# A hybrid encoder layer on eight cores: five transfers of attention key and value weights issued from GpSimd

## The chip, the cores and the metric

The kernel runs on the 8 cores of one Trainium2 chip. Each core has TensorE (PE, matmuls), VectorE (DVE), ScalarE (ACT), GpSimd (POOL) and SyncE (SP), and 16 DMA engines of its own. SyncE, ScalarE and GpSimd can issue transfers. The metric is the device time in microseconds of the slowest core; lower is better. A profile is one execution, recorded by the hardware profiler, and shown for the slowest of its cores.

## What is computed

One layer over 1024 tokens of width 1024, in float32. The combined input projection comes first; its columns go to two groups of heads:

```python
rq, rk, rv, rg, aq, ak, av = jnp.split(x @ w_in, IN_SPLITS, axis=-1)
y_ret = retention(rq, rk, rv, rg, pos)                 # 4 heads, chunks of 64, state carried over chunks
y_att = sliding_window_sink_attention(aq, ak, av, sinks, pos)   # 8 query heads, 2 key/value heads
h = layer_norm(ALPHA * x + jnp.concatenate([y_ret, y_att], -1) @ w_out)
h = layer_norm(ALPHA * h + conv_ffn(h, w_up, conv_w, conv_b, w_down))
out = h + sigmoid(h @ w_ple_gate) * (p @ w_ple_proj)
```

Each core computes 128 tokens of the output. It holds a window of 256 tokens for the keys and values near its own, and goes over the tokens ahead of them for the state of the retention.

## The kernel before, in words

Every engine has its own list of instructions, written out by hand in the order in which they run; they wait for each other on semaphores. The weights come in units of 1 MB (128 partitions x 8 KB), which go to 14 slots in SBUF; SyncE loads them in the order of the list `UNITS`, and waits for the last use of what was in the slot (`load`, L335 to L340).

Three units lead: `rk` (weights of the retention's keys), `xw` (the window of the input) and `akv` (weights of the attention's keys, 128 columns, and of its values, 128 columns). For each of the 8 tiles k of the contraction, TensorE needs a part of 128 KB of each of the three. So each of these units is cut along k into five pieces, at `LEAD_CUTS = (0, 1, 2, 4, 6, 8)`: pieces 0 and 1 have 128 KB (rows of 1 KB), pieces 2, 3 and 4 have 256 KB (rows of 2 KB) and serve two k each. Each piece is one DMA of 128 rows, with a semaphore of its own (`lead_tile`, `lead_part`, `lead_in`).

In the lead phase TensorE runs over k. Ahead of k it waits for the pieces of rk and xw, does the retention's keys (L421, two matmuls of 256 columns), then waits for the piece of akv and does the attention's keys (L426) and values (L430):

```python
for k in range(NK):
    lead_piece("rk", k)
    lead_piece("xw", k)
    ...
    lead_piece("akv", k)
```

Ahead of it stand 8 matmuls for warming up (L407), which wait for GpSimd's first memset (`ones_rms`). Behind it TensorE projects rq, aq, rg, rv (L388, L394), computes the attention's scores (L460, L465), the retention's keys of the tokens ahead (L381 to L383), turns the attention's probabilities (L487), and goes on to the state, the output projection, the feed-forward part (L680, L689 to L698) and the gate.

The other engines at the start: SyncE issues the pieces of rk, between them two of akv (pieces 1 and 3), the positions `posi` and the angle constants `cst_a`, then rq and the other units. ScalarE issues the pieces of xw and, between them, pieces 0, 2 and 4 of akv. GpSimd fills seven tiles by memset, each of which adds one to the semaphore `filled`. VectorE waits for `posi` and `cst_a`, computes angles, and rotates keys and queries. The tile of angles is followed on VectorE by a wait for all seven fills. Later ScalarE and VectorE split the tiles xT (tokens ahead) into two parts each for TensorE's matmuls (`x_hi`, L1004).

Of the kernel before, what the change touches and what calls it, by code (L numbers as in the profile page):

```python
# [73 lines left out]
LEAD_CUTS = (0, 1, 2, 4, 6, NK)  # L74
# [23 lines left out]
def build(nc, lead, xw, x_units, w_units, cst_a_in, cst_q_in, cst_b_in, small_in, pos_in, conv_in, ln2, pT_in, out):  # L98
# [3 lines left out]
    with ctx:  # L102
# [15 lines left out]
        def sem(name):  # L118
            return ctx.enter_context(nc.semaphore(name))
# [117 lines left out]
        def before(u):  # L237

            return next((v for v in reversed(UNITS[:UNITS.index(u)]) if SLOT[v] == SLOT[u]), None)
# [12 lines left out]
        lead_in = {u: [sem(f"{u}_in{j}") for j in range(len(LEAD_CUTS) - 1)] for u in ("rk", "xw", "akv")}  # L252
# [47 lines left out]
        def lead_tile(u, j):  # L300
            a, b = LEAD_CUTS[j:j + 2]
            return slots[SLOT[u]][:, a * WIN:b * WIN]

        def lead_part(u, j):

            a, b = LEAD_CUTS[j:j + 2]
            flat, at = (xw, 0) if u == "xw" else (lead, LEAD.index(u) * P * UNIT)
            return flat[at + a * P * WIN:at + b * P * WIN].rearrange("(p c) -> p c", p=P)
# [8 lines left out]
        def last_use(u):  # L317

            kind = u.rstrip("0123456789")
            j = int(u[len(kind):] or 0)  # L320
            return {"rk": (pre_proj, PRE_T), "rk_hi": (pre_proj, PRE_T), "xw": (l_x, 1),
                    "akv": (proj_v, 1), "rq": (proj_rq, 1), "aq": (proj_aq, j + 1), "rg": (proj_rg, j + 1),
                    "rv": (st_done, 1), "kx": (st_done, 1),
                    "xT": (pre_proj, 2 * j + 2),
                    "x": (kx_done, FLAT_READ[j % 4]), "x0_hi": (kx_done, FLAT_READ[0]), "x1_hi": (kx_done, FLAT_READ[1]),
                    "x2_hi": (kx_done, FLAT_READ[2]),
                    "out": (o_done, (1, 2, 2, 3)[j % 4]),
                    "up": (u_done, 2 * j + 2), "down": (down_lo_s, 2 * j + 2)}[kind]
# [3 lines left out]
        @block.sync  # L332
        def _(sp):
            def load(u):
                if before(u):  # L335

                    sp.wait_ge(*last_use(before(u)))
                src = x_units[PREVIOUS.index(u)] if u in PREVIOUS else w_units[SHARED.index(u)]
                size = UNIT // 2 if u == "x3" else UNIT
                sp.dma_start(slots[SLOT[u]][:, 0:size], src[:, 0:size]).then_inc(unit_in[SLOT[u]], 16)  # L340

            for j in range(len(LEAD_CUTS) - 1):
                sp.dma_start(lead_tile("rk", j), lead_part("rk", j)).then_inc(lead_in["rk"][j], 16)
                if j % 2:
                    sp.dma_start(lead_tile("akv", j), lead_part("akv", j)).then_inc(lead_in["akv"][j], 16)
                if j == 2:
                    sp.dma_start(posi[:, :], pos_in).then_inc(pos_s, 16)
                    sp.dma_start(cst_a[:, :], cst_a_in).then_inc(cst_a_s, 16)
            load("rq")
            sp.dma_start(cst_b[:, 0:B_IDENT], cst_q_in).then_inc(cst_q_s, 16)  # L350
            for u in ("aq0", "aq1", "rg0", "rg1"):
                load(u)
            sp.dma_start(small[:, :], small_in).then_inc(small_s, 16)
            sp.dma_start(cst_b[:, B_IDENT:B_END], cst_b_in).then_inc(cst_b_s, 16)
            for u in UNITS[UNITS.index("rv0"):UNITS.index("kx")]:
                if u not in OTHERS:
                    load(u)
            sp.dma_start(pT[:, :, :], pT_in).then_inc(pT_s, 16)
            sp.dma_start(conv[:, :, :], conv_in).then_inc(conv_s, 16)
            for u in UNITS[UNITS.index("out3"):]:  # L360
                if u == f"up{NF // 2}":

                    sp.wait_ge(o_done, 3)
                    sp.dma_start(gains[:, :, :], ln2).then_inc(gains_s, 16)
                load(u)
            sp.wait_ge(l_var, 1)
            sp.wait_ge(l_h, Z_LAST.start)
            sp.wait_ge(l_h_last, 1)
            sp.dma_start(ple_w[:, :], w_units[SHARED.index("ple")]).then_inc(ple_s, 16)
            for n, cols in enumerate(PIECES):  # L370
                sp.wait_ge(gt_add, n + 1)
                sp.dma_start(out[:, cols], o[:, cols]).then_inc(out_s, 16)
            sp.wait_ge(out_s, 16 * len(PIECES))
# [419 lines left out]
        def _(act):  # L793
# [9 lines left out]

            for j in range(len(LEAD_CUTS) - 1):
                act.dma_start(lead_tile("xw", j), lead_part("xw", j)).then_inc(lead_in["xw"][j], 16)
                if j % 2 == 0:
                    act.dma_start(lead_tile("akv", j), lead_part("akv", j)).then_inc(lead_in["akv"][j], 16)

            act.wait_ge(filled, 1)
            copy(newton[:, 0:P], ones_rms[:, :])  # L810
# [604 lines left out]
        @block.gpsimd  # L1415
        def _(pool):
            G = nc.gpsimd
            fills = [(ones_rms[:, :], 1.0 / RET_V), (akT[:, :, :], 0.0), (rqT[:, :, :, :], 0.0),
                     (ones_ln[:, :], 1.0 / MODEL), (minus_half[:, :], -0.5),
                     (eps_rms[:, :], RMS_EPS), (eps_ln[:, :], LN_EPS)]  # L1420
            for dst, value in fills:
                G.memset(dst, value).then_inc(filled, 1)
            pool.wait_ge(filled, FILLS)
            pool.wait_ge(cst_b_s, 16)
            G.tensor_scalar(alpha_ident[:, :], ident, ALPHA, None, ALU.mult).then_inc(alpha_s, 1)
            pool.wait_ge(alpha_s, 1)


            def split_lo(dst, src, hi):

                return G.tensor_tensor(dst, src, hi.bitcast(fp32), ALU.subtract)

            def unit_lo(u, hi):
                return split_lo(parts[SLOT[u]][:, :], slots[SLOT[u]][:, :], hi)

            pool.wait_ge(v_s, 1)
            G.tensor_copy(v_even[0:CHUNK, :], av[0:CHUNK, 1, :]).then_inc(v_even_s, 1)
            G.tensor_copy(v_even[CHUNK:P, :], av[CHUNK:P, 0, :]).then_inc(v_even_s, 1)  # L1440
            pool.wait_ge(v_even_s, 2)

            pool.wait_ge(n_var, 1)
            G.tensor_tensor(rstd2[:, :], var2[:, :], minus_half[:, :], ALU.pow).then_inc(n_rstd, 1)
# [113 lines left out]
```

## Time and profile before

| | us |
|---|---|
| median of 3 runs | 251.39 (251.34 to 251.48) |
| the profiled execution | 252.0 |
| span of its slowest core (core 2) | 250.5 |
| spans of the eight cores | 248.1 to 250.5 |

The span goes from the first to the last instruction of a core; the time of an execution is 1.5 us longer here. In rows of the timeline the columns are the start, the duration, engine, line and operation, what is written from what, and in brackets the idle time ahead with what ended it. "xN" merges N instructions that follow each other. SPq and ACTq are the issues of transfers: their duration is that of the issue, not of the transfer.

### The profile page before, as it was taken

The page shows a single profiled execution, that of the slowest core. Times are in us where ns is not written, and L with a number is a line of the kernel's source. Part 1 is how long each engine was busy: PE and PEld are TensorE (multiplying, and loading weights), DVE is VectorE, ACT ScalarE, POOL GpSimd, SP SyncE. Part 2 cuts the span into 40 slices and gives each one's busy share as a digit, 9 for nine tenths or more (in the row PEclk, how much of TensorE's full clock was granted, in tenths as well). Part 3 has the DMA queues.
Part 4 walks back from the last instruction along what each step waited for, and adds up shares of the span by engine and source line. Part 5 has one row for each costly group of instructions (what it writes and reads, how often), then busy time and mean ns, then how long its engine had stood idle before and what let it go on. Part 6 is the DMA issues. An engine that isn't in the chain of part 4 may idle for free.

```text
span 250.5 us, 5448 instructions; the slowest of 8 cores (248.1 to 250.5 us)
## 1 busy us (share of the span) xinstructions
PE 242.5 (97%) x1876; PEld 227.3 (91%) x1876; DVE 175.7 (70%) x373; ACT 106.0 (42%) x216; POOL 3.9 (2%) x15
## 2 busy tenths in 40 slices
PE   7899999999999999999999999999999999997994
PEld 7689999799989999999999999999999999995794
DVE  0089895789799695365887677778778568877722
ACT  0232312599441138305745445644564255351231
POOL 2000020000000000000000000000000000000000
PEclk9999999999999999999999999999999999999998
DMA  4999999993479999998589999999999999900002
GB/s 125 268 335 325 340 343 338 326 326 130 123 200 258 290 313 315 335 339 305 175 233 264 276 290 330 331 331 330 334 324 336 327 334 323 319 24 3 1 0 84
DMA packets 12218, 64.52 MB, mean 258 GB/s; under 512 B 1696, under 2 KB 3360, under 8 KB 5024
## 3 DMA queue, kind: packets, MB, share of 16 engines
q1 hardware_dynamic: 10656, 62.08, 78.1%
q10 hardware_dynamic: 1536, 2.10, 2.7%
q8 instruction: 15, 0.25, 0.4%
q14 instruction: 11, 0.09, 0.2%
HBM read 63.25 MB, written 0.52 MB: 255 GB/s over the span
## 4 chain that ended last, share of the span: by engine, by line
PE 72%; DMA 14%; DVE 6%; issue 3%; SPq 1%; ACT 1%; DVEq 0%; ACTq 0%
PE bank L680 19%; DMA slot<-w_units 10%; PE bank L388 7%; PE bank L614 6%; PE bank L381 5%; PE bank L382 5%; PE bank L383 5%; DMA slot<-lead 4%; PE bank L394 3%; PE bank L689 2%; PE bank L698 2%; PE bank L691 2%; PE bank L767 2%; PE bank L760 2%; PE bank L761 2%
## 5 line engine op out<-in xcount | busy, mean ns | idle before, releaser
L680 PEld LDWEIGHTS bank<-hT,slot 128*128 128x128 f32 x672 | 78.5, 190 | 2.2 <-issue 0.4
L680 PE MATMUL bank<-hT,slot 128*128 128x130 f32 x672 | 78.8, 275 | 0.2 <-ACT hT L941 0.2
L1339 DVE SCALAR_TENSOR_TENSOR conv_ab<-bank,conv,conv_ab 128x128 f32<-128x128 f32 x84 | 29.3, 349 | 18.0 <-ACT conv_ab L961 13.6
L1004 DVE TENSOR_TENSOR down_lo<-slot,down_hi 128x1024 fp32r<-128x1024 f32 x22 | 26.8, 1216 | 0.1
L798 ACT ACTIVATE down_hi<-slot 128x1024 fp32r<-128x1024 f32 x22 | 23.0, 1048 | 7.2 <-DMA slot<-w_units 7.2
L961 ACT ACTIVATE conv_ab<-bank,conv 128x128 f32<-128x128 f32 x42 | 19.0, 451 | 11.5 <-PE bank L680 11.5
L798 ACT ACTIVATE part<-slot 128x512 fp32r<-128x512 f32 (+2 forms) x21 | 18.6, 884 | 8.5 <-DMA slot<-lead 8.5
L1004 DVE TENSOR_TENSOR part<-slot,part 128x512 fp32r<-128x512 f32 (+2 forms) x21 | 21.1, 1015 | 0.0
L973 ACT ACTIVATE conv_ab<-conv_ab 128x128 f32<-128x128 f32 x22 | 6.8, 310 | 33.2 <-DVE conv_ab L1339 33.2
L689 PE MATMUL bank<-down_hi,g_hi 128*128 128x512 f32 x44 | 19.1, 435 | 1.6 <-DVE g_hi L1355 1.6
L388 PE MATMUL bank<-slot,slot 128*128 128x130 f32 x160 | 18.0, 275 | 0.0
L388 PEld LDWEIGHTS bank<-slot,slot 128*128 128x128 f32 x160 | 17.9, 191 | 0.0
L691 PE MATMUL bank<-down_lo,g_hi 128*128 128x512 f32 x44 | 17.2, 391 | 0.0
L614 PE MATMUL bank<-mixT,slot 128*128 128x130 f32 x128 | 15.1, 276 | 0.0
L614 PEld LDWEIGHTS bank<-mixT,slot 128*128 128x128 f32 x128 | 14.7, 191 | 0.2 <-issue 0.2
L698 PE MATMUL bank<-down_hi,g_lo 128*128 128x512 f32 x44 | 14.1, 397 | 0.0
L381 PE MATMUL bank<-k_hi,part 128*128 128x256 f32 x48 | 13.6, 283 | 0.0
L382 PE MATMUL bank<-k_lo,part 128*128 128x256 f32 x48 | 13.6, 283 | 0.0
L383 PE MATMUL bank<-k_hi,part 128*128 128x256 f32 x48 | 13.5, 281 | 0.0
L383 PE MATMUL bank<-part,part 128*128 128x256 f32 x48 | 13.5, 281 | 0.0
L689 PEld LDWEIGHTS bank<-down_hi,g_hi 128*128 128x128 f32 x44 | 8.3, 188 | 2.9 <-issue 2.0
L1215 DVE TENSOR_REDUCE w_sums<-slot 128x8 f32<-128x2048 f32 x4 | 9.0, 2282 | 2.2 <-DMA slot<-w_units 2.2
(229 smaller groups left out, 406.8 us busy)
## 6 DMA issues: line engine op xcount, KB each, us to landing
slot<-w_units SPq DMA_DIRECT2D x48, 1024.0 KB, 12.1
slot<-x_units SPq DMA_DIRECT2D x6, 1024.0 KB, 30.2
slot<-lead SPq DMA_DIRECT2D x4, 256.0 KB, 10.1
gains<-ln SPq DMA_DIRECT2D x1, 1024.0 KB, 10.7
ple_w<-w_units SPq DMA_DIRECT2D x1, 1024.0 KB, 12.6
slot<-xw ACTq DMA_DIRECT2D x3, 256.0 KB, 9.5
slot<-lead ACTq DMA_DIRECT2D x2, 256.0 KB, 9.9
slot<-x_units SPq DMA_DIRECT2D x1, 512.0 KB, 3.8
```

The source lines that it names most:

```text
L381: mm(dst, a_hi, b_hi, start=first, stop=False)
L382: mm(dst, a_hi, b_lo, start=False, stop=False)
L383: return mm(dst, a_lo, b_hi, start=False, stop=last)
L388: last = mm(dst, w(k), x(k), start=k == 0, stop=k == NK - 1)
L614: ins = mm(bank(OUT_BANK[n])[:, i * QW:(i + 1) * QW], w[:, k, (m % 2) * P:(m % 2 + 1) * P], mixT[:, k, :], start=first and k == heads[0] a ...
L680: last = mm(dst, w[:, part, k, :], x[:, k, :], start=k == 0, stop=k == NK - 1)
L689: mm(bank(D_BANK[half]), g_hi[:, f % 4, :], down_hi[:, f % 3, cols], start=False, stop=False, skip_group_check=True)
L691: mm(bank(D_BANK[half]), g_hi[:, f % 4, :], down_lo[:, f % 3, cols], start=False, stop=False, skip_group_check=True)
L698: return mm(bank(D_BANK[half]), g_lo[:, f % 4, :], down_hi[:, f % 3, cols], start=False, stop=f == NF - 1, skip_group_check=True)
L798: return A(dst, src, ACT.Copy)
L1004: return V.tensor_tensor(dst, src, hi.bitcast(fp32), ALU.subtract)
L1339: last = V.scalar_tensor_tensor(out=c, in0=u, scalar=par[:, 2 - back:3 - back], in1=c, op0=ALU.mult, op1=ALU.add)
```

## The change

GpSimd issues all five pieces of akv, behind its first memset. SyncE and ScalarE no longer issue any. The transfers themselves, their tiles and their semaphores are the same.

```diff
             for j in range(len(LEAD_CUTS) - 1):
                 sp.dma_start(lead_tile("rk", j), lead_part("rk", j)).then_inc(lead_in["rk"][j], 16)
-                if j % 2:
-                    sp.dma_start(lead_tile("akv", j), lead_part("akv", j)).then_inc(lead_in["akv"][j], 16)
                 if j == 2:
                     sp.dma_start(posi[:, :], pos_in).then_inc(pos_s, 16)
                     sp.dma_start(cst_a[:, :], cst_a_in).then_inc(cst_a_s, 16)
...
             for j in range(len(LEAD_CUTS) - 1):
                 act.dma_start(lead_tile("xw", j), lead_part("xw", j)).then_inc(lead_in["xw"][j], 16)
-                if j % 2 == 0:
-                    act.dma_start(lead_tile("akv", j), lead_part("akv", j)).then_inc(lead_in["akv"][j], 16)
...
-            for dst, value in fills:
+            for n, (dst, value) in enumerate(fills):
+                if n == 1:
+                    for j in range(len(LEAD_CUTS) - 1):
+                        pool.dma_start(lead_tile("akv", j), lead_part("akv", j)).then_inc(lead_in["akv"][j], 16)
                 G.memset(dst, value).then_inc(filled, 1)
```

## Rows read from the trace of the kernel before

**Rows 1.** The page: its first line, and busy time by engine.

```profile
span 250.5 us, 5448 instructions; the slowest of 8 cores (248.1 to 250.5 us)
...
PE 242.5 (97%) x1876; PEld 227.3 (91%) x1876; DVE 175.7 (70%) x373; ACT 106.0 (42%) x216; POOL 3.9 (2%) x15
```

**Rows 2.** Timeline of TensorE, the lead phase: start, duration, line, [idle before, releaser].

```profile
4.96 1.84 PE L421 MATMUL bank<-slot,slot 128*128 128x256 f32 x4
...
7.96 1.10 PE L421 MATMUL bank<-slot,slot 128*128 128x256 f32 x4 [0.29 <-DMA slot<-xw]
...
11.62 0.67 PE L426 MATMUL bank<-slot,slot 128*128 128x256 f32 x2 [0.65 <-DMA slot<-lead]
...
14.31 1.03 PE L421 MATMUL bank<-slot,slot 128*128 128x256 f32 x4
15.65 0.67 PE L426 MATMUL bank<-slot,slot 128*128 128x256 f32 x2 [0.31 <-DMA slot<-lead]
...
16.60 1.03 PE L421 MATMUL bank<-slot,slot 128*128 128x256 f32 x4
...
21.83 8.43 PE L388 MATMUL bank<-slot,slot 128*128 128x130 f32 x74
```

**Rows 3.** Timeline of SyncE's issues: akv 1, cst_a, rk 3, akv 3.

```profile
1.97 0.42 SPq L345 DMA_DIRECT2D slot<-lead  x1
...
3.38 0.43 SPq L348 DMA_DIRECT2D cst_a<-cst_a_in  x1
3.86 0.64 SPq L343 DMA_DIRECT2D slot<-lead  x1
4.54 1.82 SPq L345 DMA_DIRECT2D slot<-lead  x1
```

**Rows 4.** Timeline of ScalarE's issues: akv 0, xw 1 and 2, akv 4.

```profile
1.52 0.44 ACTq L807 DMA_DIRECT2D slot<-lead  x1
1.99 0.94 ACTq L805 DMA_DIRECT2D slot<-xw  x2
...
4.57 1.90 ACTq L807 DMA_DIRECT2D slot<-lead  x1
```

**Rows 5.** Issues by narrow windows (last: us to landing): xw 1, cst_a, rk 3, akv 3, akv 4.

```profile
slot<-xw ACTq DMA_DIRECT2D x1, 128.0 KB, 5.8
...
cst_a<-cst_a_in SPq DMA_DIRECT2D x1, 17.0 KB, 8.9
...
slot<-lead SPq DMA_DIRECT2D x1, 256.0 KB, 10.0
...
slot<-lead SPq DMA_DIRECT2D x1, 256.0 KB, 11.0
...
slot<-lead ACTq DMA_DIRECT2D x1, 256.0 KB, 11.3
```

**Rows 6.** Windows of 2 us: engines' busy time, PE clock, DMA share, GB/s.

```profile
4.00:6.00 2.00, 2.00 (x9) 1.82 (x9) 0.00 (x0) 0.00 (x0) 0.00 (x0) 1.00 0.60 163
6.00:8.00 2.00, 1.71 (x10) 1.35 (x8) 0.00 (x0) 1.44 (x2) 0.00 (x0) 1.00 0.71 197
8.00:10.00 2.00, 2.00 (x11) 1.75 (x12) 0.00 (x0) 0.16 (x1) 0.00 (x0) 1.00 0.99 290
```

**Rows 7.** Core 5, DMA share in tenths, 40 slices of 3 to 11 us.

```profile
DMA  9997799884000006545689789799899899669998
```

**Rows 8.** Timeline of GpSimd, its first memset of the kernel.

```profile
1.06 0.20 POOL L1422 MEMSET ones_rms<- 128x128 f32 x1 [0.37 <-POOLq L1551]
```

**Rows 9.** Timeline of VectorE: its first instruction, the scores, the last probabilities.

```profile
12.38 0.30 DVE L1012 CAST pos<-posi 128x262 f32<-128x262 int32 x1 [12.38 <-DMA cst_a<-cst_a_in]
...
44.31 0.49 DVE L1149 TENSOR_SCALAR bank<-bank,small 128x256 f32<-128x256 f32 x1 [2.12 <-PE bank L460]
...
55.34 0.41 DVE L1142 TENSOR_TENSOR probs_h<-probs_h,stat 8x256 f32<-8x256 f32 x1
```

**Rows 10.** Timeline of TensorE, the transposition of the probabilities.

```profile
56.80 1.04 PE L487 MATMUL bank<-cst_b,probs 128*128 128x128 f32 x8
```

## Prediction

> **What bounds the kernel now.** I read the page first. TensorE is busy for 97% of the span [rows 1], so whatever holds it up is paid at the end. The holds are easiest to find where the digits of its busy time are low, in the first slices, so I went to its timeline from 0 to 22 us [rows 2]. There the reader sees the lead phase: for each k two groups for the retention keys (L421), one for the attention keys (L426) and one for the values (L430). Undisturbed, one k takes 1.74 us: three of them fill 16.60 to 21.83. The phase starts at 4.96 and ends at 21.83, 16.87 us for eight k that need 8 x 1.74 = 13.9. About 2.9 us are lost. The brackets say where: 0.29 on xw before k = 1, 0.65 on lead at 11.62 (akv piece 2), 0.31 on lead at 15.65 (akv piece 3). The bracket is the smaller part of each loss, since TensorE's modelled ends run into it: k = 4 takes from 14.31 to 16.60, 2.29 us, so it loses 0.55.
>
> Then I asked why the pieces come late. The two issuing engines hand out a piece every 0.45 us, until the eighth of each: both sit blocked at the same time, SyncE in akv piece 3 for 1.82 us and ScalarE in akv piece 4 for 1.90 us [rows 3, 4]. Issue time plus time to landing [rows 5] gives the landings on core 2: xw piece 1 at 7.8, cst_a at 12.28, rk 3 at 13.9, akv 3 at 15.5, akv 4 at 15.9. The reader is to see that the two queues advance in step, piece by piece and not byte by byte: cst_a, 17 KB, is the sixth on SyncE and takes its turn between pieces of 256 KB; the eighth of SyncE and the eighth of ScalarE land 0.33 us apart.
>
> Last, the rate. Between 4 and 8 us the DMA engines are busy 0.60 and 0.71 of the time and move 163 and 197 GB/s, where 8 to 10 us has 0.99 and 290 [rows 6]. On core 5, in slices of 0.2 us from 3 us on, the share falls to zero for about a microsecond from 5 us on [rows 7]. So there is a hole: pieces have been issued, have not landed, and no engine works on one. It coincides with the blocked issues. Against 290 GB/s, 4 to 8 us lacks (127 + 93) GB/s x 2 us = 440 KB, 1.5 us of transfer.
>
> **What is removed and added.** Two issues leave SyncE (0.42 and 1.82 us), three leave ScalarE (two like that of 0.44, and 1.90 us) [rows 3, 4]. ScalarE does nothing urgent behind them: a table load, and then it waits for data, so its 2.8 us are worth nothing. On SyncE, rk pieces 2 to 4, posi, cst_a and rq are issued earlier, by 0.4 us ahead of the block and about 2 us behind it. Issue alone is worth nothing either, where the queue ahead is what delays the landing.
>
> GpSimd gets five issues after its first memset, that is at about 1.26 us [rows 8]. The six other memsets come behind them. TensorE's warm-up needs only the first; the others are first needed by VectorE behind its whole work on the angles, which does not begin before 12.38 [rows 9]. So they may be 10 us late for nothing. No row shows an issue from GpSimd. Bounds: below, the 0.42 us of an unblocked issue; above, the 1.90 us of a blocked one. Five of them end at 3.4 or at 10.8 us. I take 1 us each, nearer the unblocked end because nothing stands ahead of them, so that akv piece 4 is handed out at about 6.3. Even the slow bound ends before VectorE's first instruction.
>
> The Trainium skill ("SBUF — State Buffer", Who interferes with whom) says that a DMA from GpSimd has its descriptors written by GpSimd's cores, which certain VectorE operations lock out. By that rule this change is harmed only if its issues last beyond VectorE's start, and the sum above does not change.
>
> **The order, which speaks against the change.** The six pieces of 128 KB are the first six before and after, now two to a queue. Call T2 the time when the last of them has landed; before it is 7.8 (xw 1). From there to 15.9 the queues land ten pieces: rk 2, xw 2, posi, akv 2, cst_a, xw 3, rk 3, xw 4, akv 3, akv 4, in 8.1 us, 0.81 us each.
>
> After, with three queues in step, SyncE's order is rk 2, posi, cst_a, rk 3, and ScalarE's xw 2, xw 3, xw 4, GpSimd's akv 2, akv 3, akv 4. In the third, fourth and fifth turn nine pieces land, and only then rk 3, the tenth. But k = 4 begins with rk 3. Before, it was the seventh of SyncE (13.9), and only the attention part of k = 4, half a k later, waited for akv 3. So after: k = 4 starts at T2 + 8.1 + 0.1, and the phase ends four k later, T2 + 8.2 + 6.97 = T2 + 15.2. With T2 unchanged at 7.8 that is 23.0, 1.1 us later than 21.83. If GpSimd's queue lags so that akv 4 lands behind rk 3 (it is not needed before k = 6), one piece fewer stands ahead: 22.2, 0.3 later. If akv 3 lags too: 21.4, 0.5 earlier.
>
> **The hole, which speaks for it.** If the starved engines were waiting for descriptors from the two blocked issuers, a third issuer with five pieces ready fills the hole, and T2 and all behind it move by up to 1.5 us. If the cause lies elsewhere, by nothing. I have no row that decides; the zero share speaks for descriptors, the fact that issued pieces were standing by speaks against the issue as cause. I take half, 0.75 us.
>
> **Sum.** T2 = 7.05, nine pieces of 0.81 = 7.25, 0.1, four k of 1.743 = 6.97: the lead phase ends at 21.4, 0.45 us earlier than 21.83. Both ends: 1.5 of the hole and eight pieces give 19.9; the transfers for k = 2 and 3 then stop it at about 20.2, 1.6 earlier. Nothing of the hole and ten pieces give 1.1 later.
>
> **What becomes of it.** TensorE's next join with a transfer that is not its own is the transposition of the attention's probabilities at 56.80 [rows 10]. The last of them are ready at 55.34 + 0.41 = 55.75 [rows 9], 1.05 us earlier, and that chain goes back to xT piece 1, whose landing is set by the transfer stream. So 0.45 us passes; of a large gain only 1.05 passes plus what the stream itself gained. cst_a becomes the fifth of three queues, at worst 2.2 us later (T2 plus nine pieces, less a filled hole); VectorE's chain then starts later, and it has 2.12 us of waiting at 44.31 to absorb that [rows 9]. If that cover were gone, the scores' maxima and then the transposition would be late.
>
> The profiled execution took 252.0 us, 1.5 beyond its span of 250.5, and 0.6 above the median. Its forecast is 251.55; on the median of 251.39, 250.9.
>
> **Rivals.** A difference below 0.2%, 0.5 us, can't be told from none.
>
> - *The hole stays, the order costs.* The engines, not the issuers, are the limit: T2 stays 7.8, rk 3 lands tenth or ninth, +0.3 to +1.1, about 252.1. For it: the share is 0.99 from 8 us on, where there is nothing to gain. It decides from T2 later than 7.3 with ten pieces. 27%. The Trainium skill ("DMA: Bandwidth & Descriptors", Issuing engines are not separate DMA queues) states that DMAs of all issuers run on the same 16 engines and that spreading them saves only issue time; that is this rival's first half, and the step-by-step landings agree with it.
> - *A full gain.* The hole is filled and GpSimd's pieces lag only where they are not needed: 1.2 to 1.6 us, about 250.0, held by the transposition's slack. 20%.
> - *The first piece from GpSimd is late.* TensorE needs akv piece 0 at 4.96 + 1.84 = 6.8 [rows 2], and from there half a k and seven whole ones, 0.87 + 7 x 1.743 = 13.1 us. If it lands after 8.7, this alone sets the end. At 10.5, an estimate of a first issue that takes 4 us more than my bound allows, it is +1.8: 253.2. Nothing in the rows speaks for it. 8%.
> - *The change moves the issues and nothing else.* The akv waits vanish and equal waits for xw and rk take their place: 251.4. 5%.
>
> The forecast, a gain of 0.45 with its own range 250.4 to 251.4, has 40%. Half of it is beyond 0.2%: faster 0.20 + 0.20 = 0.40. Slower is the late first piece and three quarters of the order rival: 0.28. The rest, 0.32, is no change. The range, 249.8 to 252.4, takes in the full gain and the costs of the order, and leaves out the late first piece and the outermost of the others.
>
> **What would show it.** In the profile after: GpSimd's issues of 1 us, ended before 7; a share above 0.8 in 4 to 8 us (hole filled) or again near 0.65; no wait of L426 on lead, but one of L421 at k = 4; cst_a landing after 12.3. The prediction is wrong if T2 does not move while the phase gets shorter, if GpSimd's queue does not share in step with the others, or if the slowest core is one whose time is set later than this phase.

## The result, and the profile after

The changed kernel is slower by 0.9%. Its median is 253.43 us (252.39 to 255.33, four runs), that of the kernel before 251.39 in the same comparison: a ratio of 1.0092 (95% interval 1.0053 to 1.0131), 2.0 us more, where 250.9 and at most 252.4 had been predicted. Run again later as a control, the same kernel gave 1.0051 (1.0024 to 1.0077). Here and below ratios leave out executions in which the cores of one die ran at a lower clock and which took about 20 us longer.

The profiled execution took 253.02 us; its slowest core is core 6. The page of the changed kernel: the span, the busy times by engine, and the DMA queues (packets, MB, share of 16 engines). These answer to [rows 1].

```profile
span 251.5 us, 5448 instructions; the slowest of 8 cores (248.9 to 251.5 us)
...
PE 242.3 (96%) x1876; PEld 227.0 (90%) x1876; DVE 175.9 (70%) x373; ACT 106.4 (42%) x216; POOL 7.8 (3%) x20
...
q1 hardware_dynamic: 10368, 61.69, 72.9%
q10 hardware_dynamic: 1104, 1.44, 1.8%
q0 software_dynamic: 336, 1.05, 1.8%
```

There is a new queue, q0, GpSimd's. It moves akv, 1.05 MB, in 336 packets: by the trace 256 of 4 KB and 80 of 4 bytes, 16 of these for each piece. q10, ScalarE's, moves 1.44 MB in 1104.

The lead phase on TensorE, core 6, against [rows 2]: start, duration, line, and in brackets the idle time with what ended it.

```profile
4.95 1.91 PE L419 MATMUL bank<-slot,slot 128*128 128x256 f32 x4
8.43 0.67 PE L424 MATMUL bank<-slot,slot 128*128 128x256 f32 x2 [1.56 <-DMA slot<-lead]
...
11.69 0.67 PE L424 MATMUL bank<-slot,slot 128*128 128x256 f32 x2 [1.28 <-DMA slot<-lead]
...
17.60 1.10 PE L419 MATMUL bank<-slot,slot 128*128 128x256 f32 x4 [1.05 <-DMA slot<-lead]
...
24.64 0.61 PE L386 MATMUL bank<-slot,slot 128*128 128x130 f32 x4
```

Before, nobody waited for akv piece 0. Now TensorE stands in the middle of k = 0 (L424) until 8.43 and in the middle of k = 1 until 11.69, and rk piece 3 is late for k = 4 (L419, 17.60). The phase ends at 24.64; on this core it ended at 22.12 before. Over the eight cores the mean end goes from 22.00 to 23.46. The same core before the change, with akv piece 0 in k = 0, the start of k = 1 and the end of the phase:

```profile
5.87 0.67 PE L426 MATMUL bank<-slot,slot 128*128 128x256 f32 x2
...
8.28 1.10 PE L421 MATMUL bank<-slot,slot 128*128 128x256 f32 x4 [1.29 <-DMA slot<-xw]
...
22.12 4.07 PE L388 MATMUL bank<-slot,slot 128*128 128x130 f32 x35
```

The issues on core 6, GpSimd's then SyncE's, against [rows 3, 8].

```profile
1.58 2.89 POOL L1420 DMA_DIRECT2D slot<-lead  x5 [0.32 <-issue]
```

```profile
1.06 1.34 SPq L343 DMA_DIRECT2D slot<-lead  x3
2.44 0.44 SPq L345 DMA_DIRECT2D posi<-pos_in  x1
2.92 0.43 SPq L346 DMA_DIRECT2D cst_a<-cst_a_in  x1
3.40 2.57 SPq L343 DMA_DIRECT2D slot<-lead  x2
```

Five issues in 2.89 us, 0.58 each: GpSimd hands out its last piece at 4.47, earlier than forecast. ScalarE's five pieces take from 1.06 to 3.41. So all pieces but SyncE's last are handed out by 4.5. And yet the landings, against [rows 5]: first what is issued at 1.5 to 1.7 (pieces 1 of SyncE and ScalarE, piece 0 of GpSimd), then akv piece 1 and cst_a; the last number is us from issue to landing.

```profile
slot<-lead SPq DMA_DIRECT2D x1, 128.0 KB, 2.8
slot<-xw ACTq DMA_DIRECT2D x1, 128.0 KB, 3.0
slot<-lead POOLq DMA_DIRECT2D x1, 128.0 KB, 6.7
...
slot<-lead POOLq DMA_DIRECT2D x1, 128.0 KB, 9.2
...
cst_a<-cst_a_in SPq DMA_DIRECT2D x1, 17.0 KB, 13.7
```

Three transfers of 128 KB are issued together; those of the hardware queues land after 3 us, GpSimd's after 6.7. The windows of core 6, against [rows 6] (of core 2).

```profile
4.00:6.00 2.00, 2.00 (x9) 1.82 (x9) 0.00 (x0) 1.09 (x2) 1.73 (x7) 1.00 0.73 45
6.00:8.00 2.00, 0.86 (x3) 0.14 (x1) 0.00 (x0) 0.00 (x0) 0.00 (x0) 1.00 0.87 237
8.00:10.00 2.00, 1.57 (x9) 1.50 (x10) 0.00 (x0) 0.00 (x0) 0.00 (x0) 1.00 0.90 281
```

The gap of 4 to 8 us is still there, and on this core, the extreme one, deeper: 45 GB/s in its first half (125 on this core before; on the mean of the eight cores 123, and 139 before). The share of 0.73 beside 45 GB/s means that packets are open that hardly move. Which ones, the queues of core 6 from 4 to 6 us say, of the kernel before and then of the changed one (packets, MB, share).

```profile
q1 hardware_dynamic: 140, 0.13, 20.0%
q10 hardware_dynamic: 136, 0.12, 18.9%
```

```profile
q0 software_dynamic: 15, 0.05, 36.1%
q1 hardware_dynamic: 13, 0.03, 31.8%
q10 hardware_dynamic: 11, 0.01, 5.5%
```

The two queues that moved 0.25 MB now move 0.04, and GpSimd's 0.05 beside them. GpSimd's 15 packets hold the engines for 36.1% of 16 x 2 us, 0.77 us each. On the mean of the cores its packets of 4 KB take 0.67 us each when they start between 4 and 5 us, and 0.19 between 7 and 8. So what the third queue put into the gap are packets that take long; why the first ones do, no run shows.

Downstream, the transposition of the probabilities on core 6, before and after, and VectorE's first instruction after, against [rows 9, 10].

```profile
57.09 1.03 PE L487 MATMUL bank<-cst_b,probs 128*128 128x128 f32 x8
```

```profile
59.61 1.04 PE L485 MATMUL bank<-cst_b,probs 128*128 128x128 f32 x8
```

```profile
16.74 0.30 DVE L1008 CAST pos<-posi 128x262 f32<-128x262 int32 x1 [16.74 <-DMA cst_a<-cst_a_in]
```

The transposition is later by 2.52, just what the phase lost. All of the delay passes. On seven of the cores the transposition moved by the phase's delay to 0.1 us.

### The profile page after: what moved, and what is told of

Same layout as the page of the kernel before. It is cut to its first block, busy times and chain, and to the rows that moved or that the text cites. A ratio compares the mean times of both kernels' runs of the same rounds, so it can differ in the third digit from the quotient of the medians.

```text
span 251.5 us, 5448 instructions; the slowest of 8 cores (248.9 to 251.5 us)
## 1 busy us (share of the span) xinstructions
PE 242.3 (96%) x1876; PEld 227.0 (90%) x1876; DVE 175.9 (70%) x373; ACT 106.4 (42%) x216; POOL 7.8 (3%) x20
## 3 DMA queue, kind: packets, MB, share of 16 engines
q10 hardware_dynamic: 1104, 1.44, 1.8%
q0 software_dynamic: 336, 1.05, 1.8%
## 4 chain that ended last, share of the span: by engine, by line
PE 74%; DMA 15%; DVE 6%; issue 3%; SPq 1%; ACT 1%; DVEq 0%; ACTq 0%
PE bank L678 20%; DMA slot<-w_units 9%; PE bank L386 7%; PE bank L612 6%; DMA slot<-lead 6%; PE bank L379 5%; PE bank L380 5%; PE bank L381 5%; PE bank L392 3%; PE bank L687 2%; PE bank L696 2%; PE bank L689 2%; PE bank L765 2%; PE bank L759 2%; PE bank L758 2%
## 6 DMA issues: line engine op xcount, KB each, us to landing
slot<-xw ACTq DMA_DIRECT2D x3, 256.0 KB, 12.4
```

## The experiments

The table holds means over the eight cores of the profiled executions: the start of k = 1, 2 and 4 and the end of the lead phase, read from TensorE's timeline; GB/s from 4 to 8 us; and KB moved from 4 to 6 us on the queues of SyncE, ScalarE and GpSimd.

| kernel | ratio (95%) | k=1 | k=2 | k=4 | end | GB/s 4-8 | KB 4-6: SP, ACT, POOL |
|---|---|---|---|---|---|---|---|
| before | | 8.26 | 10.35 | 14.76 | 22.00 | 166 | 146, 131, 0 |
| changed | 1.0092 (1.0053-1.0131) | 9.00 | 11.92 | 16.43 | 23.46 | 188 | 75, 74, 96 |
| changed, again | 1.0051 (1.0024-1.0077) | 9.27 | 12.17 | 16.67 | 23.70 | 180 | 78, 84, 104 |
| 1 piece 0 back on ScalarE | 1.0099 (1.0072-1.0126) | 10.03 | 13.20 | 16.96 | 23.94 | 188 | 94, 74, 100 |
| 2 posi, cst_a last | 1.0023 (1.0000-1.0045) | 9.41 | 12.92 | 17.20 | 24.17 | 184 | 93, 86, 100 |
| 3 the same, without GpSimd | 1.0001 (0.9978-1.0025) | 7.99 | 10.43 | 14.86 | 21.82 | 175 | 141, 121, 0 |
| 4 xw on GpSimd | 1.0107 (1.0075-1.0139) | 11.55 | 14.17 | 17.92 | 24.90 | 178 | 73, 75, 100 |
| 5 filled wait | 1.0056 (1.0035-1.0076) | 9.29 | 11.83 | 16.99 | 24.02 | 177 | 74, 71, 96 |
| 6 akv 3, 4 on GpSimd | 1.0088 (1.0056-1.0119) | 9.89 | 12.71 | 17.30 | 24.32 | 195 | 54, 71, 171 |
| 7 posi, cst_a on GpSimd | 1.0067 (1.0042-1.0093) | 9.10 | 11.77 | 16.39 | 23.52 | 176 | 94, 95, 108 |
| 8 akv 3, 4 late on GpSimd | 1.0104 (1.0079-1.0129) | 8.14 | 10.38 | 14.60 | 24.23 | 191 | 159, 143, 0 |
| 9 pieces 2 held back | 1.0148 (1.0119-1.0177) | 7.67 | 12.82 | 17.64 | 24.62 | 203 | 5, 30, 269 |
| 10 before, third issues held | 1.0002 (0.9985-1.0018) | 7.58 | 10.12 | 14.68 | 22.08 | 184 | 144, 145, 0 |
| 11 all of akv on ScalarE | none | 8.29 | 11.28 | 16.11 | 29.02 | 193 | 205, 108, 0 |

Kernels 1 to 4 ran on one chip, the control and 5 to 7 on another, 8 to 11 on a third, each beside the kernel before; only 5 to 7 have the changed kernel beside them on their chip, and the phase of each kernel is read from one execution. In the changed kernel the delay is 0.74 us at k = 1, 1.57 at k = 2, 1.67 at k = 4 and 1.46 at the end. So the first six pieces decide, and rk 3 at k = 4, on which the forecast turned, adds 0.1 to the mean.

**1 and 4: who issues what TensorE needs first.** One kernel gives akv piece 0 back to ScalarE; another swaps xw and akv.

```diff
# 1, ScalarE's loop
+                if j == 0:
+                    act.dma_start(lead_tile("akv", j), lead_part("akv", j)).then_inc(lead_in["akv"][j], 16)
# 1, GpSimd's loop
-                    for j in range(len(LEAD_CUTS) - 1):
+                    for j in range(1, len(LEAD_CUTS) - 1):
# 4: "akv" in ScalarE's loop, "xw" in GpSimd's
```

> The changed kernel, with akv piece 0 alone issued from ScalarE again, behind xw piece 0; pieces 1 to 4 stay with GpSimd. Theory LATE (the first transfers of GpSimd's queue land late, 6.7 us after the issue, and TensorE stands at k = 0 and 1 for them): the wait of L424 at k = 0 (0.6 to 2.1 us by core) is gone, piece 1 lands at about 8.3 to 9 and costs at most 0.5 at k = 1; lead phase about 1.2 shorter, time about 252.0. Theory ORDER (rk piece 3 stands behind nine other pieces, and it alone sets the end): k = 4 starts when it did, time within 0.4 of the changed kernel, 253.

> The changed kernel with xw and akv exchanged: GpSimd issues the five pieces of xw, ScalarE those of akv. LATE: xw piece 0 lands at about 8.3 in place of 4.7, and TensorE can do nothing ahead of it, so the whole lead phase begins there: 0.9 us later than in the changed kernel, which did the rk half of k = 0 while it waited; time 254 to 254.5. ORDER: which unit GpSimd carries makes no difference, 253.

In 1 the wait at k = 0 is gone but for 0.33 us on one core, and in its place xw 1 stops k = 1, at 10.03 on the mean. It is ScalarE's third piece here and not its second; but it was the third in the kernel before too, where k = 1 began at 8.26. Core 5, TensorE:

```profile
11.63 2.05 PE L419 MATMUL bank<-slot,slot 128*128 128x256 f32 x4 [4.92 <-DMA slot<-xw]
```

The ratio is no lower: 1.0099, where the changed kernel has 1.0092 and 1.0051. A late start of GpSimd's first piece is therefore not all: without that piece as much is lost. Nor is it ORDER: only one core waits for rk 3. In 4 whatever GpSimd issues is late again: TensorE can't begin k = 0 before about 8 us on xw 0.

**2 and 3: the order.** posi and cst_a move behind rk 4, in the changed kernel and in the one before.

```diff
             for j in range(len(LEAD_CUTS) - 1):
                 sp.dma_start(lead_tile("rk", j), lead_part("rk", j)).then_inc(lead_in["rk"][j], 16)
-                if j == 2:
-                    sp.dma_start(posi[:, :], pos_in).then_inc(pos_s, 16)
-                    sp.dma_start(cst_a[:, :], cst_a_in).then_inc(cst_a_s, 16)
+            sp.dma_start(posi[:, :], pos_in).then_inc(pos_s, 16)
+            sp.dma_start(cst_a[:, :], cst_a_in).then_inc(cst_a_s, 16)
```

> The changed kernel, with posi and cst_a issued behind rk piece 4 on SyncE, so that rk pieces 3 and 4 are two turns earlier. ORDER: the wait of L419 at k = 4 (0.25 to 1.05 us on five cores) is gone, rk piece 3 lands 1.5 to 3 us earlier, time 252.3 or less. LATE: the waits at k = 0 and k = 1 stay, and k = 4 is then ready anyway on three cores: time 253.2, unless the later start of VectorE (17 to 18 us) makes it worse.

> The kernel before (no transfer from GpSimd), with posi and cst_a issued behind rk piece 4 on SyncE. ORDER, taken to the kernel before: akv piece 3 becomes the sixth on SyncE in place of the eighth and lands 2 to 3 us earlier (about 13 in place of 15.5), the waits at k = 4 vanish, lead phase 0.5 to 1 shorter, time 250.6. If bytes alone count and not turns: rk and akv pieces land within 0.5 us of before, 251.4. If VectorE's start, which goes from 12.4 to about 17, was not covered: 252 or more.

The wait for rk 3 at k = 4 vanishes in 2, and the phase ends no earlier (24.17): what rk 3 had cost was time that longer waits at k = 0 and 1, and a lower clock behind them (see 5), now take. For the phase LATE was right. For the time it was not: the ratio of 1.0023 is what ORDER had put down, and it is lower than that of any other kernel with this delay. A ratio goes by the slowest core. By the mean span of the eight cores, over the same executions, 2 is 0.86 us above the kernel before, 1 is 1.45 and the control 1.10, so a part of the difference is which core is the slowest. I have no reason for the rest, and that the order costs time behind the phase is not excluded.

In 3 the phase ends 0.2 us earlier and the time does not change. VectorE starts at 17.0 there and not at 12.8, and TensorE then waits for its part of xT (0.62 us on core 0, none before), so the transposition comes 0.3 us later on the mean.

**The control.** The three kernels behind it ran on its chip.

> The changed kernel once more, as the control for the three kernels that run on the same chip. LATE (the first pieces from GpSimd have not landed when the DMA engines' gap of 4 to 7 us begins, and land at about 8) and every other theory expect what the first comparison gave: ratio 1.005 to 1.013, waits of 0.6 to 2.1 us for akv piece 0 at k = 0.

The ratio came out as expected. The waits at k = 0 are 1.1 to 2.6 us on seven of the cores, and core 0 has none.

**5: the clock.** After some of the long waits TensorE's granted clock falls. Core 2 of the changed kernel waits 2.07 us for akv 0, until 8.69; its windows (last columns: clock, DMA share, GB/s):

```profile
8.00:10.00 2.00, 1.31 (x7) 1.26 (x8) 0.00 (x0) 0.00 (x0) 0.00 (x0) 0.91 1.00 292
10.00:12.00 2.00, 2.00 (x6) 1.59 (x5) 0.00 (x0) 0.00 (x0) 0.00 (x0) 0.50 1.02 283
12.00:14.00 2.00, 2.00 (x10) 1.81 (x10) 0.00 (x0) 0.00 (x0) 0.00 (x0) 0.74 0.99 326
```

0.50 is 1.2 GHz, and k = 1 takes 3.40 us there (9.64 to 13.04), not 1.74. The kernel before keeps 1.00 on all cores from 2 to 16 us. To tell this cost from that of the wait, the wait is filled with matmuls:

```diff
+                if k == 0:
+                    for _ in range(7):
+                        mm(bank(6)[:, 0:P], ones_rms[:, :], ones_rms[:, :], start=True, stop=True)
                 lead_piece("akv", k)
```

> The changed kernel with seven idle matmuls (into a bank not yet in use, about 1.5 us) between the retention part of k = 0 and the wait for akv piece 0, so that TensorE works while it waits. LATE alone: the piece lands when it landed, the phase ends as in the control or up to 0.5 us later on cores whose piece came early; ratio that of the control, within 0.002. CLOCK (a part of the loss is that TensorE's granted clock falls to 0.50 after a wait of 2 us): the granted clock stays 1.00 on all cores from 8 to 16 us; lead phase shorter by about 1 us on those cores that lose it; ratio 0.002 to 0.005 below the control, with a narrower spread.

The clock stays at 1.00 on all cores from 2 to 16 us, and the ratio is 1.0056 beside 1.0051: nothing is gained. Core 2 of this kernel shows why:

```profile
6.66 2.10 PE L425 MATMUL bank<-ones_rms 128*128 128x128 f32 x14
8.59 0.60 PE L427 MATMUL bank<-slot,slot 128*128 128x256 f32 x2
...
14.04 0.67 PE L427 MATMUL bank<-slot,slot 128*128 128x256 f32 x2 [1.74 <-DMA slot<-lead]
```

What a core saves at full clock it then waits for the next piece of akv. Here the clock's fall is a consequence that costs little by itself.

**6 and 7: things on GpSimd's queue that nobody needs early.** Both start from the kernel before. 6 gives GpSimd the pieces 3 and 4 of akv only, 7 only posi and cst_a.

```diff
# 6, GpSimd behind its first memset; SyncE keeps akv 1, ScalarE akv 0 and 2
+                    for j in (3, 4):
+                        pool.dma_start(lead_tile("akv", j), lead_part("akv", j)).then_inc(lead_in["akv"][j], 16)
# 7, at the same place; SyncE's two issues go
+                    pool.dma_start(posi[:, :], pos_in).then_inc(pos_s, 16)
+                    pool.dma_start(cst_a[:, :], cst_a_in).then_inc(cst_a_s, 16)
```

> The kernel before, with only akv pieces 3 and 4 issued by GpSimd; pieces 0 to 2 stay on ScalarE and SyncE. LATE: pieces 3 and 4 are first needed at about 13 and 17 us, by when they have long landed; no wait for akv at k = 0, lead phase ends as before within 0.5 us; ratio 0.998 to 1.001. QUEUE (a transfer on GpSimd's queue takes from the others' pieces whichever it is, since its packets are larger): xw 1 and rk 1 land later, TensorE waits for these at k = 1, ratio over 1.004.

> The kernel before, with posi and cst_a (both small) issued by GpSimd in place of SyncE, and all of akv where it was. LATE: nothing that TensorE needs early goes through GpSimd; VectorE starts earlier than 12.4; rk 3 moves two turns ahead; lead end the same or up to 0.5 earlier; ratio 0.997 to 1.001. ORDER (posi and cst_a ahead of rk 3 cost a turn each): rk 3 lands 1 to 1.6 us earlier than 13.9. QUEUE: waits for rk or xw at k = 1, ratio over 1.003.

Both are slower, 1.0088 and 1.0067: the late start (LATE) falls as the whole cause, since here nothing that TensorE needs early comes from GpSimd. QUEUE expected the ratios and the waits at k = 1. Core 6 of kernel 6, TensorE, and its queues from 4 to 6 us:

```profile
10.45 1.10 PE L421 MATMUL bank<-slot,slot 128*128 128x256 f32 x4 [3.43 <-DMA slot<-xw]
```

```profile
q0 software_dynamic: 38, 0.14, 77.2%
q10 hardware_dynamic: 40, 0.03, 11.3%
q1 hardware_dynamic: 21, 0.02, 2.9%
```

The reader should set the packets against the MB: GpSimd's queue has 38, ScalarE's 40, SyncE's 21; but GpSimd's packets carry 0.14 MB and the others' 0.05 together. On the mean of the cores GpSimd's 46 packets carry 171 KB, ScalarE's 81 carry 71 and SyncE's 59 carry 54: fewer turns and most of the bytes. The piece that waits (xw 1, in rows of 1 KB) gets 1 KB in a turn, where a turn of GpSimd's moves 4 KB of a piece that TensorE needs at about 13 us. The Trainium skill ("DMA: Bandwidth & Descriptors", Queues, rings and completion order) says that each DMA engine goes round its queues packet by packet; the counts of GpSimd and ScalarE on core 6 agree with that, the means only roughly. In 7 VectorE starts at 8.8 to 10.5 and not at 12.4, which is worth nothing, and xw 1 is late by 0.8 us.

**8: the same two pieces, but later.** GpSimd waits until the early pieces have landed.

```diff
+                    pool.wait_ge(lead_in["xw"][1], 16)
+                    pool.wait_ge(lead_in["rk"][1], 16)
                     for j in (3, 4):
```

> As the kernel before, with akv pieces 3 and 4 from GpSimd, but GpSimd waits until xw piece 1 and rk piece 1 have landed before it issues them (at about 8 us). SHARE (all queues draw on the same 16 DMA engines; what moves on GpSimd's queue is taken from the pieces of the other two, so the total by 8 us is unchanged and the pieces that TensorE needs first come later): with nothing on GpSimd's queue before 8 us, xw 1 lands as in the kernel before, the wait at k = 1 is 0.3 to 1.3 us again, lead phase ends at 22.0 on average within 0.4 us, ratio 0.997 to 1.002. GPSIMD (transfers on GpSimd's queue harm whenever they run): lead phase over 23 us, ratio above 1.004.

The two halves of this run answer differently. Until k = 4 it goes as before to 0.2 us (8.14, 10.38, 14.60): with GpSimd's queue empty, xw 1 comes in time. So the first half of SHARE holds: 6 and 8 differ only in when GpSimd issues, and what it moves in the first 8 us is what makes xw 1 late. But the ratio is 1.0104, for the pieces issued at 9.28 on core 0 (7.6 to 9.5 on the others) are slow to land: core 0, the issue's landing, and TensorE waiting for piece 3 in k = 4.

```profile
slot<-lead POOLq DMA_DIRECT2D x2, 256.0 KB, 9.3
```

```profile
18.38 0.77 PE L426 MATMUL bank<-slot,slot 128*128 128x256 f32 x2 [2.89 <-DMA slot<-lead]
```

Before, akv 3 landed at 15.5 [rows 3, 5]. By 9 us the stream of the other two queues is dense, and GpSimd's queue moves only 2 KB before 12 us, on the mean of the cores. Its first packet comes 4.1 to 4.6 us after the issue, where the changed kernel has 2.2 to 2.5. The queues of core 0 from 9 to 13 us have no packet of GpSimd's:

```profile
q10 hardware_dynamic: 410, 0.75, 63.6%
q1 hardware_dynamic: 422, 0.48, 36.9%
```

VectorE, whose work the prediction had named as a danger to GpSimd's issues, is idle there until 12.81, so it is not the reason for the first 3.5 us of that. The sharing by turns of experiment 6 does not show in these rows; whether GpSimd's packets were not ready or got no turn stays open. The number that GPSIMD expected came, by another way than it says: the transfers did no harm to others, they were late themselves.

**9: the hardware queues held back.** The changed kernel, with pieces 2 of SyncE and ScalarE issued only when akv 0 has landed.

```diff
# SyncE; the same on ScalarE ahead of xw 2
+                if j == 2:
+                    sp.wait_ge(lead_in["akv"][0], 16)
                 sp.dma_start(lead_tile("rk", j), lead_part("rk", j)).then_inc(lead_in["rk"][j], 16)
```

> The changed kernel, but SyncE and ScalarE issue their piece 2 only when akv piece 0 has landed, so that the two hardware queues can't run ahead of GpSimd's. SHARE: with 512 KB ahead of it in place of about 1 MB, akv 0 lands at 5.5 to 7, TensorE's wait for it at k = 0 is under 0.5 us; but pieces 2 begin later, and the phase ends at 22.5 to 23.5. LATE (a transfer from GpSimd takes its 6.7 us whatever the others do): akv 0 lands at 8 or later as in the changed kernel, the others' pieces 2 come after it, the phase ends later than 24 and the ratio is over 1.010.

With less beside it, akv 0 lands 4.8 us after its issue on the mean of the cores, at 6.4; in the changed kernel it took 6.3 us, to 7.9. k = 1 starts at 7.67, 1.3 earlier. That is SHARE, and against LATE. The end of the phase (24.6) and the ratio (1.0148) are not what SHARE had put down, and the reason is the hold itself: from 4 to 6 us GpSimd's queue moves 269 KB, much of it needed later, and the others only 35, since their next pieces are issued when akv 0 has landed. Now pieces 2 are late; k = 2 waits 2.0 to 3.8 us for xw. Core 0, where k = 0 no longer waits:

```profile
6.83 0.67 PE L426 MATMUL bank<-slot,slot 128*128 128x256 f32 x2
...
13.20 2.00 PE L421 MATMUL bank<-slot,slot 128*128 128x256 f32 x4 [3.52 <-DMA slot<-xw]
```

**10: the gap.** The kernel before, with the third issues held until the first have landed.

```diff
# SyncE; on ScalarE with "xw"
+                if j == 2:
+                    sp.wait_ge(lead_in["rk"][0], 16)
```

> The kernel before, but SyncE and ScalarE issue their third pieces only when rk piece 0, or xw piece 0, has landed (at about 4.5 us). If the gap of 4 to 7 us comes from many transfers being issued at once (the two blocked issues of 1.8 us fall into it), then with only six pieces issued it is filled: over 230 GB/s from 4 to 7 us, xw 1 lands by 7, lead phase 0.5 to 1 us shorter, ratio 0.996 to 0.998. If the gap is there whatever is issued, it stays near 140 GB/s, and the later issue costs 0 to 1 us: ratio 1.000 to 1.004.

The block is gone (on core 2 no issue of SyncE's up to 9 us takes more than 0.74 us, against 1.82), and the gap stays: 171, 118 and 186 GB/s in the three slices from 4 to 7 us (188, 89 and 149 before), and the ratio is 1.0002. The blocked issues are not its cause. With fewer pieces beside xw 1, k = 1 begins 0.7 us earlier; by k = 4 that is spent. In the thirteen kernels it is there whoever issues, whatever and however much: 166 to 203 GB/s from 4 to 8 us. What its cause is stays open.

**11: unequal queues without GpSimd.** The five pieces of akv all on ScalarE, between those of xw.

```diff
                 act.dma_start(lead_tile("xw", j), lead_part("xw", j)).then_inc(lead_in["xw"][j], 16)
-                if j % 2 == 0:
-                    act.dma_start(lead_tile("akv", j), lead_part("akv", j)).then_inc(lead_in["akv"][j], 16)
+                act.dma_start(lead_tile("akv", j), lead_part("akv", j)).then_inc(lead_in["akv"][j], 16)
```

> The kernel before, with the five pieces of akv all on ScalarE's queue, between those of xw; SyncE's queue has rk, posi and cst_a alone. No transfer on GpSimd's queue. SHARE: the two queues still share evenly, so SyncE's runs ahead to rk 3 and 4 and rq, while ScalarE's ten pieces take their turns at half the rate: xw 1 lands 1 to 2 us later, ratio over 1.004, as bad as GpSimd's. GPSIMD (only the software queue does harm): lead phase within 0.5 us of the kernel before, ratio 0.998 to 1.002.

Only one of its executions counts for a ratio, at 259.3 us where the kernel before has 251.31 in the median: some 3% longer, from a single time. The lead phase can be read from the profiled execution, since the clock is 1.00 on all cores up to 24 us. It does not begin as SHARE expected: k = 1 starts at 8.29, as in the kernel before. But k = 4 is 1.4 us late, and the phase ends at 29.0, later than with GpSimd: SyncE's queue runs ahead (VectorE, which needs cst_a, starts at 9.5 to 10.9), ScalarE's ten pieces lag, and k = 6 waits for akv 4. Core 0:

```profile
24.70 0.67 PE L424 MATMUL bank<-slot,slot 128*128 128x256 f32 x2 [2.56 <-DMA slot<-lead]
```

So a long phase needs no GpSimd: two queues with their work out of proportion deliver out of the order of need as well. But this loss comes behind k = 1, so it does not stand for the loss of the first 8 us in the changed kernel; there GpSimd's large packets and late start have their part.

## Why the prediction was wrong

**The step that failed is T2**, the landing of the last of the six first pieces: 7.05 was predicted from 7.8, by half a gap filled. On core 6 it was akv piece 1, for which TensorE waits until 11.69; xw 1, the last before, ended its wait at 8.28 there. By the landings T2 went from 7.8 to 10.2 on core 2, and from 8.1 to 10.6 on the mean of the cores. The next term erred the other way: rk 3 landed 5.6 us behind T2 and not 7.25, since rk 2 and xw 2 landed beside akv 1 and not behind it. So on the mean it was 10.6 + 5.6 + 0.3 + 7.0 = 23.5, where 7.05 + 7.25 + 0.1 + 6.97 = 21.4 had been predicted. Two assumptions stand behind T2.

*"A third issuer fills the hole."* It was issued early enough, and the gap did not fill. By 8 us the queues had moved 1224 KB on the mean of the cores and 1134 before: 90 KB more, of the 440 that were missing. Experiment 10 shows that the blocked issues, the reason given, are not the cause.

*"Three queues in step."* They are not. GpSimd's queue has its first packet at 3.8 us (core 6), 2.2 us after its first issue, where those of SyncE and ScalarE come 1.0 and 1.4 us after theirs. The Trainium skill ("DMA: Bandwidth & Descriptors", Latency and other measured facts) gives about 1 us and 0.6 to the first byte; the order agrees, and the trace has about twice both. By 4 us the other two have moved 458 of the 512 KB of their pieces 0 and 1, GpSimd's 12, and they go on with pieces 2. By 8 us, at a rate that rose little (from 4 to 8 us 188 GB/s against 166, and 203 at most, in experiment 9), SyncE's queue has moved 545 KB, ScalarE's 495 and GpSimd's 184, where TensorE needs rk, xw and akv in equal parts. xw 1 lands 4.2 us after its issue in place of 6.1, and TensorE can't use it before akv 0 has come. The prediction had named a GpSimd queue out of step as a sign of being wrong, but had weighed its lag only at akv 3 and 4, where it would help (22.2 and 21.4).

So what decides is the share of each queue in a rate that changes little, and whether what moves is what TensorE needs next. Experiments 6, 8 and 9 show it from three sides: unneeded pieces on GpSimd's queue delay the needed ones; taken out of the first 8 us they do not; with less beside it, GpSimd's first piece comes 1.5 us sooner. How the engines share their turns among three queues is argued from counts of packets, not shown.

**The other steps.** GpSimd's issues: 0.58 us each, the lower bound being 0.42; I had taken 1. That did no harm. The issues off SyncE and ScalarE worth nothing: right. rk 3 late at k = 4: it came, on five of the eight cores, by 0.25 to 1.05 us; but the loss was complete before. cst_a, to be later by 2.2 us at worst, let VectorE start 2.1 us later on the mean of the cores, and 4.1 on core 6 (16.74 against 12.67); it stayed hidden, since the transposition moved by no more than the phase. Three slips of the working change nothing: nine pieces of 0.81 are 7.29; cst_a's worst case is 2.1 by its own terms; ten pieces cost over 0.5 us from T2 = 7.1 on. The gain or loss of the phase passing to the transposition: right, 2.52 of 2.52 on core 6.

After the transposition a part is given back, which the prediction only named as a way to be wrong. On core 2, the slowest before, the phase and the transposition are 1.84 later, and the span is 250.5 both times. The last of the feed-forward part waits there for VectorE: before, TensorE had 1.58 us of idle time at it.

```profile
228.54 0.47 PE L689 MATMUL bank<-down_hi,g_hi 128*128 128x512 f32 x1 [1.58 <-DVE g_hi L1355]
```

After, VectorE's g_hi starts at 228.06 in place of 228.10, and TensorE comes too late to wait:

```profile
228.06 0.29 DVE L1351 TENSOR_TENSOR g_hi<-conv_ab 128x128 fp32r<-128x128 f32 x1 [0.24 <-PE bank L696]
```

That slack differs between cores (1.58, 0.81 and 0.50 us on cores 2, 3 and 6 before, none on the other five), so the mean span grows by 0.65 us where the phase lost 1.46, and the slowest core is another.

**The rivals.** *The first piece from GpSimd is late* had 8% and 253.2, and it is nearest, but its time is right by luck: akv 0 lands at 8.3 on core 6 and at 7.9 on the mean, so the point given, 8.7, was not reached, and by its own sum it would have cost nothing. Its reason (a slow issue) was wrong, and experiments 1 and 6 show that the piece's own lateness is only one form of the loss. *The hole stays, the order costs* was right in that the hole stays. Its second half does not explain the phase, which stays long in experiment 2 without the order; for the time, the low ratio of that run leaves it open. The chance of slower, 0.28, was too low because the forecast put every loss to a rate, an order or a slow issue, and none to the shares.

## What to carry to other kernels

Here a third issuing queue added little bandwidth (166 to 188 GB/s where it counted); it gave the rate out in other shares. Where the first pieces decide, count the bytes that each queue moves before the moment of need, and give no queue a turn with what is needed later, however small or early it is. A piece that is handed out earlier need not land earlier: on the mean of the cores rk 3 was handed out 0.5 us earlier here and landed 1.9 us later.

## What the runs showed of the hardware

- GpSimd's queue moves these pieces in packets of 4 KB (256 of them for 1.05 MB), whether their rows have 1 or 2 KB; the queues of SyncE and ScalarE move one row at a time. Its share in bytes was 171 of 296 KB from 4 to 6 us in experiment 6, with 46 of 186 packets.
- GpSimd's first packets took long: 0.67 us each from 4 to 5 us in the changed kernel, 0.81 in experiment 6, and 0.19 to 0.24 from 7 to 8 us.
- Between 4 and 7 us after the start the DMA engines move 142 to 191 GB/s in all kernels, half to two thirds of the 284 that the kernel before has from 8 us on; sooner, later or fewer issues do not fill that gap.
- After some waits TensorE's granted clock was 0.50 for a few us: behind 2.07 us on core 2 of the changed kernel, behind 4.92 on core 5 of experiment 1, on six cores of experiment 2. After others as long it stayed at 1.00: 3.15 us on core 0 of experiment 1, 3.43 on core 6 of experiment 6. With matmuls in the wait it stays at 1.00, and the time is the same.
- akv 3, issued by GpSimd at 7.6 to 9.5 us into a dense stream, lands 8.2 to 9.0 us later; issued at 1.6 us it lands after 6.3 to 7.1.
